# First feed-forward's up product: eight of its 22 weight slots as 2x2 block products of seven products each

**Profiler page.** The page is one execution under the profiler, slowest core; times in us unless marked ns, Lnnn a source line. Parts: engine busy times, 40 slices in busy tenths (PEclk is TensorE's granted clock), DMA queues, the critical chain, the costliest instruction groups (busy, mean ns, idle before and its releaser), DMA issues.

```text
span 2039.6 us, 31753 instructions
## 1 busy us (share of the span) xinstructions
PE 2018.3 (99%) x12798; PEld 1696.1 (83%) x12798; DVE 1227.1 (60%) x2042; ACT 927.2 (45%) x1708; POOL 412.2 (20%) x402
## 2 busy tenths in 40 slices
PE   8999999999999999999999999999999999999998
PEld 7987567888888888878878999888877779999887
DVE  4744766565555344676676899433645558897334
ACT  4345664443333334523335566322545556665322
POOL 7500000000000000223331365000533112562000
PEclk9999999999999999999999999999999999999999
DMA  7336413333332222222213233322332232233222
GB/s 169 102 96 91 58 42 94 93 104 103 96 90 103 103 104 93 74 84 83 81 47 104 75 101 110 120 103 93 121 97 83 73 99 67 84 104 134 103 85 81
DMA packets 167535, 191.18 MB, mean 94 GB/s; under 512 B 18818, under 2 KB 137133, under 8 KB 167389
## 3 DMA queue, kind: packets, MB, share of 16 engines
q1 hardware_dynamic: 163469, 175.25, 27.2%
q0 software_dynamic: 3904, 13.90, 3.7%
q10 hardware_dynamic: 16, 0.00, 0.0%
HBM read 181.79 MB, written 7.34 MB: 93 GB/s over the span
## 4 chain that ended last, share of the span: by engine, by line
PE 96%; DVE 2%; ACT 1%; issue 1%; POOL 0%; DMA 0%; SPq 0%; POOLq 0%; DVEq 0%; ACTq 0%
PE bank L2713 27%; PE bank L2612 9%; PE bank L2614 8%; PE bank L2613 8%; PE bank L3325 4%; PE bank L3324 4%; PE bank L3323 4%; PE bank L2651 2%; PE bank L2652 2%; PE bank L2653 2%; PE bank L3226 2%; PE bank L2883 1%; PE bank L3228 1%; PE bank L3227 1%; PE bank L3247 1%; PE bank L3249 1%
## 5 line engine op out<-in xcount | busy, mean ns | idle before, releaser
L1748 DVE TENSOR_TENSOR WHL<-raw,WHL 128x1024 fp32r<-128x1024 f32 (+2 forms) x357 | 457.9, 1290 | 440.7 <-ACT WHL L1077 440.4
L1077 ACT ACTIVATE WHL<-raw 128x1024 fp32r<-128x1024 f32 (+2 forms) x357 | 333.9, 939 | 511.5 <-PE bank L2713 325.7
L2713 PE MATMUL bank<-WHL,HXh 128*128 128x512 f32 x1344 | 362.2, 390 | 0.0
L2612 PE MATMUL bank<-HXh,WHL 128*128 128x512 f32 x752 | 298.3, 397 | 0.0
L2713 PEld LDWEIGHTS bank<-WHL,HXh 128*128 128x128 f32 x1344 | 251.4, 188 | 52.8 <-issue 1.2
L2614 PE MATMUL bank<-HXh,WHL 128*128 128x512 f32 x752 | 293.2, 390 | 0.0
L2613 PE MATMUL bank<-HXl,WHL 128*128 128x512 f32 x576 | 224.3, 389 | 0.0
L2713 PE MATMUL bank<-WHL,HXl 128*128 128x512 f32 x672 | 208.3, 389 | 0.0
L2612 PEld LDWEIGHTS bank<-HXh,WHL 128*128 128x128 f32 x752 | 141.2, 188 | 33.3 <-issue 4.0
L2614 PEld LDWEIGHTS bank<-HXh,WHL 128*128 128x128 f32 x752 | 141.1, 188 | 30.1
L888 POOL TENSOR_SCALAR small<-small 128x1 f32<-128x1 f32 x24 | 7.8, 325 | 761.0 <-ACT PB L1165 760.9
(11 more groups left out here) (380 smaller groups left out, 4442.2 us busy)
## 6 DMA issues: line engine op xcount, KB each, us to landing
raw<-in_mlp_w_up_dram SPq DMA_DIRECT2D x64, 512.0 KB, 4.7
raw<-in_mlp_w_down_dram SPq DMA_DIRECT2D x64, 512.0 KB, 4.1
raw<-in_w_up_dram SPq DMA_DIRECT2D x44, 512.0 KB, 5.2
raw<-in_a_w_in_dram SPq DMA_DIRECT2D x32, 512.0 KB, 4.5
raw<-in_w_in_dram SPq DMA_DIRECT2D x22, 512.0 KB, 4.7
raw<-in_w_down_dram SPq DMA_DIRECT2D x22, 512.0 KB, 3.7
raw<-in_w_kv_dram SPq DMA_DIRECT2D x16, 512.0 KB, 4.4
rel_dram<-GB POOLq DMA_DIRECT2D x1, 5120.0 KB, 54.6
```

The lines of the kernel that those rows point to most:

```text
L1077: return a.activation(dst, src, ACT.Copy, **k)
L1748: v.tensor_tensor(dst(1), src, dst(0).bitcast(F32), ALU.subtract).then_inc(w_lo, 1)
L2612: m.matmul(b[:, :], w[0][:, k, :], x[0][:, k, :], start=(k == 0), stop=False)
L2713: ins = m.matmul(ybank(tt, h, 1 if name == "down" else 0)[:, :], x, w[:, h * HALF:(h + 1) * HALF], start=(k == 0 and i == 0), stop=(k == n ...
```

**Old kernel.**

| what | before |
|---|---|
| time, median of 3 runs | 2041.4 us (2041.12 to 2041.47) |
| the profiled execution | 2041.83 us, span 2039.6 us |
| TensorE matmul busy (PE) | 2018.3 us, 99% |
| TensorE weight load busy (PEld) | 1696.1 us, 83% |
| VectorE busy (DVE) | 1227.1 us, 60% |
| ScalarE busy (ACT) | 927.2 us, 45% |
| GpSimd busy (POOL) | 412.2 us, 20% |
| granted TensorE clock | 0.999 |
| a half slot of `w_up`, 512 KB, issue to landing | 5.2 us (median) |

**Reference program.**

```python
D_MODEL = 1024
SEQ = 512
D_FF = 2816
CONV_WIDTH = 3

def _causal_dwconv(u, w, b):
    c = u.shape[-1]
    y = lax.conv_general_dilated(u, w[:, None, :].astype(u.dtype), window_strides=(1,), padding=[(CONV_WIDTH - 1, 0)], dimension_numbers=('NWC', 'WIO', 'NWC'), feature_group_count=c)
    return y + b

...
        h = _rmsnorm(x, g_pre_ffn[i])
        u = _causal_dwconv(h @ w_up[i], w_conv[i], b_conv[i])
        a, v = u[..., :D_FF], u[..., D_FF:]
        x = x + _rmsnorm((jax.nn.gelu(a) * v) @ w_down[i], g_post_ffn[i])
```

**Patch.** Slots 6, 8, ..., 20 of `up` become pairs: the slot's two feature tiles and the two halves of the 512 tokens and of the contraction form a 2x2 block product, computed by Strassen's algorithm in Winograd's form with seven products. Each pair needs four sums of weight blocks (GpSimd), seven units to split, seven sums of results (VectorE) and one copy (ScalarE); the pair's result goes to `uT` in SBUF, from which the convolution reads it. Four sums of activation blocks are made once, by VectorE and ScalarE during the first slots. A pair's products go to banks 4 to 7, so the transposes of `ptok`, which also use banks 4 and 5, move to slot 9. The convolution's buffer moves from `PB` to `BIG`. The diff, cut (functions that only moved and bookkeeping of counts are left out):

```diff
 LHS = ("A11", "A12", "S4", "S2", "S1", "S3", "A22")
 SUMS = ("S1", "S2", "S4", "S3")
 NSUM = 7
+PTURN = 9
+UPJ = (6, 8, 10, 12, 14, 16, 18, 20)
+PAIR0 = {"up": 0, "up0": len(UPJ), "up1": len(UPJ) + NPAIR}
...
 def strassen_slot(name, i):
 
-    return name in UPS and 2 * i >= NCL
+    return name in UPS and 2 * i >= NCL or name == "up" and i in UPJ
...
-        cv = PB[:, 0:3072].rearrange("p (b a t) -> p b a t", b=2, a=3)
+        cv = big(12288, 3072).rearrange("p (b a t) -> p b a t", b=2, a=3)
...
@@ -636,10 +654,13 @@
             if w not in extra:
                 n = 1 if strassen_slot(*slots[units[w][0]][:2]) else 2
                 ring_place[w] = half_place % (2 * HL)
-                ring_before[w] = latest.get(ring_place[w] + n - 1)
+                ring_before[w] = max((latest[ring_place[w] + h] for h in range(n) if ring_place[w] + h in latest),
+                                     default=None)
                 for h in range(n):
                     latest[ring_place[w] + h] = w
                 half_place += n
+                if slots[units[w][0]][0] == "up" and n == 1 and units[w][1] == len(LHS) - 1:
+                    half_place += 1
...
+            def pair_begin(name, q):
+
+                n = PAIR0[name] + q
+                split(upto(unit_at[name, "A11", q]))
+                act.wait_ge(st_full, len(LHS) * n + 2)
+                if n:
+                    act.wait_ge(st_sum, NSUM * (n - 1) + 2)
+                copy(partial(name)[0], st_bank(name, q, 0)).then_inc(st_keep, 1)
+
             for j in range(NFF):
-                if j == 10:
-                    for k in range(2):
-                        act.wait_ge(pt_in_psum, k + 1)
-                        copy(pTh[:, k, :], bank[4 + k][:, :]).then_inc(pt_hi, 1)
                 if j >= 2:
                     act.wait_ge(u_ready, j - 1)
+                if j in (1, 2, 3, 4):
+                    rhs_high(0, j - 1)
+                if j in UPJ:
+                    q = UPJ.index(j)
+                    pair_begin("up", q)
+                    for part in LHS[1:]:
+                        split(upto(unit_at["up", part, q]))
                 for s in range(2):
                     f = s * NFF + j
-                    wait_group("up", 2 * j + s)
-                    a.activation(cv[:, j % 2, s, :], bank[(GT["up"][0] + 2 * j + s) % 4][:, :], ACT.Identity,
+                    if j in UPJ:
+                        act.wait_ge(st_sum, NSUM * q + 6 + s)
+                        src = uT[:, j + s, :]
+                    else:
+                        wait_group("up", conv_tile(j, s))
+                        src = bank[(GT["up"][0] + conv_tile(j, s)) % 4][:, :]
+                    a.activation(cv[:, j % 2, s, :], src, ACT.Identity,
                                  bias=cols[:, C_BCONV + f:C_BCONV + f + 1],
                                  scale=tapcol(2, f)).then_inc(conv_act, 1)
-                    if f < 2 * NFF - 1:
-                        split(unit_at["up", 2 * j + s] + HL)
+                    if j not in UPJ and f < 2 * NFF - 1:
+                        split(upto(unit_at["up", 2 * j + s]))
                     if j == NFF - 1 and s == 0:
+                        act.wait_ge(st_full, len(LHS) * len(UPJ))
                         rows_begin(uT, "down", lambda k: (u_ready, k + 1))
-                act.wait_ge(conv_vec, 2 * j + 1)
+                    if j == PTURN and s == 0:
+                        for k in range(2):
+                            act.wait_ge(pt_in_psum, k + 1)
+                            copy(pTh[:, k, :], bank[4 + k][:, :]).then_inc(pt_hi, 1)
+                act.wait_ge(*((st_conv, 2 * q + 1) if j in UPJ else (conv_vec, conv_tile(j) + 1)))
                 a.activation(cv[:, j % 2, 2, :], cv[:, j % 2, 0, :], ACT.Gelu_apprx_tanh).then_inc(gelu_ready, 1)
...
+            def pair_sums(name, q, row1, row2, early=None, late=None):
+
+                n = PAIR0[name] + q
+                at = len(LHS) * n
+                (c11, c12), (c21, c22) = ([x[:, HW2 * i:HW2 * (i + 1)] for i in range(2)] for x in (row1, row2))
+                m1, u2, u4 = partial(name)
+
+                def add(dst, x, j):
+                    v.tensor_tensor(dst, x, st_bank(name, q, j), ALU.add).then_inc(st_sum, 1)
+
+                vec.wait_ge(st_full, at + 2)
+                vec.wait_ge(st_keep, n + 1)
+                add(c11, m1, 1)
+                split(upto(unit_at[name, "A11", q]))
+                split(upto(unit_at[name, "A12", q]))
+                vec.wait_ge(st_full, at + 4)
+                add(u2, m1, 3)
+                split(upto(unit_at[name, "S4", q]))
+                split(upto(unit_at[name, "S2", q]))
+                if early is not None:
+                    early()
+                vec.wait_ge(st_full, at + 6)
+                vec.wait_ge(st_sum, NSUM * n + 2)
+                add(u4, u2, 4)
+                add(c21, u2, 5)
+                vec.wait_ge(st_sum, NSUM * n + 3)
+                add(c22, u4, 5)
+                add(c12, u4, 2)
+                if late is None:
+                    split(upto(unit_at[name, "S1", q]))
+                vec.wait_ge(st_full, at + 7)
+                vec.wait_ge(st_sum, NSUM * n + 4)
+                add(c21, c21, 6)
+                if late is not None:
+                    late()
+                split(upto(unit_at[name, "S3", q]))
+
             for j in range(NFF):
-                if j == 10:
-                    for k in range(2):
-                        vec.wait_ge(pt_hi, k + 1)
-                        v.tensor_tensor(pTl[:, k, :], bank[4 + k][:, :], pTh[:, k, :].bitcast(F32),
-                                        ALU.subtract).then_inc(pt_lo, 1)
+                if j in (4, 5):
+                    for i in (0, 1) if j == 4 else (2, 3):
+                        rhs_low(0, i)
+                if j in UPJ:
+                    q = UPJ.index(j)
+                    pair_sums("up", q, uT[:, j, :], uT[:, j + 1, :])
                 for s in range(2):
                     f = s * NFF + j
                     if j == NFF - 1 and s == 1:
                         rows_split("down", uT)
-                    b = wait_group("up", 2 * j + s)
+                    b = uT[:, j + s, :] if j in UPJ else wait_group("up", conv_tile(j, s))
                     vec.wait_ge(conv_act, 2 * j + s + 1)
                     y = cv[:, j % 2, s, :]
                     for tap, sh in ((1, 1), (0, 2)):
@@ -2219,12 +2335,22 @@
                             chain(ins)
                             chain.settle()
                         else:
-                            ins.then_inc(conv_vec, 1)
-                    if f < 2 * NFF - 1:
-                        split(unit_at["up", 2 * j + s] + HL)
-                vec.wait_ge(conv_vec, 2 * j + 2)
+                            ins.then_inc(st_conv if j in UPJ else conv_vec, 1)
+                    if j in UPJ:
+                        if s:
+                            split(upto(unit_at["up", "A22", q]))
+                    elif f < 2 * NFF - 1:
+                        split(upto(unit_at["up", 2 * j + s]))
+                    if j == PTURN and s == 0:
+                        for k in range(2):
+                            vec.wait_ge(pt_hi, k + 1)
+                            v.tensor_tensor(pTl[:, k, :], bank[4 + k][:, :], pTh[:, k, :].bitcast(F32),
+                                            ALU.subtract).then_inc(pt_lo, 1)
+                vec.wait_ge(*((st_conv, 2 * q + 2) if j in UPJ else (conv_vec, conv_tile(j, 1) + 1)))
                 vec.wait_ge(gelu_ready, j + 1)
                 v.tensor_tensor(uT[:, j, :], cv[:, j % 2, 2, :], cv[:, j % 2, 1, :], ALU.mult).then_inc(u_ready, 1)
+                if j < 4:
+                    rhs_block(0, j, 1)
...
-                        pe.wait_ge(ps_free[GT["up"][1]], GT["up"][2] + 2 * NFF)
+                        pe.wait_ge(conv_vec, conv_tile(NFF))
+                    elif k == 0 and tt == 2 and name == "down":
+                        pe.wait_ge(st_sum, NSUM * len(UPJ))
...
-            split_features("up", 20, None, i0=4)
-            pe.wait_ge(p_in, 16)
-            for k in range(2):
-                for tt in range(TT):
-                    ins = m.transpose(bank[4 + k][:, tt * P:(tt + 1) * P], ptok[:, tt, k * P:(k + 1) * P], ident[:, :])
-                ins.then_inc(pt_in_psum, 1)
-            split_features("up", 2 * NFF, None, i0=20)
+            def block(name, q, part, x, i):
+
+                w = unit_at[name, part, q]
+                pe.wait_ge(w_lo, w + 1)
+                wh, wl = (split_buf(w, j).rearrange("p (k c) -> p k c", k=KD // 2) for j in range(2))
+                dst = st_bank(name, q, i)
+                for k in range(KD // 2):
+                    m.matmul(dst, wh[:, k, :], x[0][:, k, :], start=(k == 0), stop=False)
+                    m.matmul(dst, wh[:, k, :], x[1][:, k, :], start=False, stop=False)
```

(184 more changed lines are left out.)

29 lines of the change are left out of this document (6 added, 23 removed).

**Predicted.** The prediction took TensorE to bound the kernel in the middle of the up product: 6.4 us of matmuls saved, less about 1.4 us of stalls, gives -5.0 us, so 2036.4 us, range 2034.2 to 2043.0.

**After the run.** The edit cost 0.58% of the run time.

| | before | after |
|---|---|---|
| time, median | 2041.7 us (2041.12 to 2042.44) | 2053.58 us (2052.31 to 2054.12) |
| ratio, 95% interval | | 1.0058 [1.0047, 1.0068] |
| profiled span | 2039.6 us | 2051.9 us |
| VectorE busy | 1227.1 us | 1290.3 us |
| GpSimd busy | 412.2 us | 460.6 us |

A forecast was written before the change was run, and what follows sets the result against it.

The forecast's parts named there:

- What a pair saves: In the up product, a pair takes 10.08 us against a slot's 10.88: 0.80 us off each of eight slots, 6.4 us.
- The step that failed: VectorE at a plain slot and a pair: 19.7 us of work in TensorE's 20.96, 94%; about 1.4 us lost to stalls.
- The way to the other side: VectorE waits per pair for ScalarE's early splits and a late load, 2.6 us: 2045.7 us; slower by over 0.2%, chance 0.17.

**Why the prediction was wrong.**

The main cause: the change took 6.4 us of matmuls away and made a closed chain through VectorE, ScalarE and the weight loads: a load starts only after the last split of a slot, that split stands in the queues behind a pair's sums and convolution, and these stand behind the first splits of what the load brings. The chain needs 22.57 us for a pair and a plain slot, while their matmuls need 20.98 and two plain slots before needed 21.76. Waits of TensorE and slower matmuls behind them cost 17.9 us, so the kernel went from 2041.7 to 2053.6 us. With the two engines' queues put in another order and nothing else changed, it took 2039.4 us; with GpSimd's sums cut to a sixteenth of their columns in the old order, 2039.3; with both, 2035.7.

- *What a pair saves.* Forecast: 84 matmuls of 256 tokens take 10.08 us where 48 of 512 took 10.88, 6.4 us over eight slots. Right: the undisturbed pair took 10.11 us, and with both remedies the kernel was 5.5 us faster than the kernel before timed beside it, TensorE waiting only 0.4 us in the stage.
- *The step that failed: VectorE has 19.7 us of work in 20.96, so some 1.4 us of stalls.* The work was even less, 35.3 of 45 us, 17.7 us for a pair and a plain slot, and the price was 17.9 us. The sum of work was the wrong test. VectorE takes its instructions in program order, and sat idle for 4 us of each period in front of splits that were not ready, 2.65 of it for weights that had not landed, with finished work for the present pair queued behind. In the run with both queues reordered it was busier, 19.87 of 20.98 us, near the 19.7 forecast, and TensorE had no wait in that stretch. The Trainium skill, "PSUM — Partial Sum Buffer", section "Engine vs sequencer instructions", says that the queues of ScalarE, VectorE and GpSimd are strictly first in, first out; the timeline here agrees, with sums whose products were complete made only behind a split that ended 10 us after the first sum.
- *The way to the other side.* It was named: ScalarE splits the next pair's first units ahead of the convolution and waits for a load that starts only after the last split, 22.3 us per period, 2045.7 us. The loop was right; the chance of 0.17 was too low and the price, 4.3 us, too small. That the period came so near (22.57) is partly luck: it was added up from 19.7 us of work and 2.6 of wait, and measured were 17.7 of work and 4.9 idle. Missed were that VectorE's queue had the same splits ahead of six of the pair's seven sums, because the skipped half place was missing in the ring's bookkeeping, and that the delay is paid outside the pairs too: 6.8 us at the transposes in slot 9, 3.5 us at the down product.
- *GpSimd.* The prediction counted it only in VectorE's busy time. Its sums follow the landing of the same load and so fall on the two splits that all else waits for: 2.92 us with them, 1.35 with the sums cut short. These 1.6 us make the difference between a chain of an estimated 21.0 us, which just fits, and 22.57. The Trainium skill, "SBUF — State Buffer", section "SBUF: two separate sides", says that GpSimd and a VectorE operation with two inputs in SBUF exclude each other; the trace agrees in that such operations took twice as long beside GpSimd's, while VectorE's sums with one input in a bank stayed at 0.41 us beside them. That the one stands still while the other works is not shown by itself.
- *Neither alone is the cause.* Each remedy gives back about 14.2 us and both together 17.9, not 28.5: the stalls appear when the chain outgrows the matmuls, and either shortening or opening it is enough for most of it. Reordering VectorE's queue alone gave 3.4 us (2050.2): the chain then ran through ScalarE's queue, with the slowed convolution in it (5.55 instead of 2.99 us). Moving the transposes ahead of the first pair gave nothing clear of the scatter (2052.5), with more pairs stalled instead.

The 3.7 us between the reordered kernel with full and with short sums are lost at the transposes of slot 9. There VectorE makes the low part of `ptok` 4.0 us later, behind a convolution of 5.84 instead of 2.98 us and two splits of 2.38 instead of 1.29, and TensorE waits 2.4 us for it and then runs at the lower clock for a while. Left open: no run moved the transposes in the reordered kernel, none reordered ScalarE's queue alone, and why one load ahead of the transposes took 6.99 us instead of 5.24 is not shown.

**What to carry to other kernels.**

When a change adds work to an engine that feeds TensorE, do not stop at the sum of its work: write down its instructions in program order, mark each that waits for a load, and ask what finished work stands behind it. If the load itself starts on an instruction of the same queue, that is a loop; compare its length with TensorE's period, including what slows its members. Where a helper derives the order from bookkeeping, check what it yields, since a skipped ring place here silently moved six sums behind another slot's splits.

**What the runs showed of the hardware.**

VectorE's operations with both inputs in SBUF took about twice as long beside GpSimd's: four convolution steps 5.55 to 5.85 us instead of 2.99, two splits 2.92 instead of 1.35; its sums with one input in a bank stayed at 0.41 us. TensorE's clock fell behind some of its waits: behind 1.85 us at the down product the granted clock was 0.55 over a stretch of two microseconds, and behind 5.1 us at the transposes 0.50, the lower level of 1.2 GHz, with 0.43 us from one matmul of 512 to the next instead of 0.227. The kernel with both queues reordered showed 0.50 behind a wait of 2.4 us, where its matmuls of 256 came 0.21 us apart instead of 0.12. Behind the waits of 1.3 us at the late pairs the matmuls kept their steps.
